# One kernel step, inverse levels two to four: two 32-wide squares per matmul through 64-wide weights with zero quarters

## The chip, the cores and the metric

The kernel runs on 1 core of one Trainium2 chip. The metric is device time in microseconds; before the change the median of 3 runs is 1526.67 us (1525.82 to 1526.74).

## The reference

One inference step of a one-layer hybrid trunk on 16 meta tokens, 1024 prompt frames and 64 sample frames. The layer makes an RMS norm, one input projection, an RWKV-7 head group (8 heads of 64), a sliding-window attention group, one output projection with a residual, and an MLP with squared ReLU. What matters here is the RWKV-7 recurrence, written token by token in the reference:

```python
def wkv_step(S, inp):
    r_t, w_t, k_t, v_t, a_t, b_t = inp
    sa = jnp.einsum('bhij,bhj->bhi', S, a_t)
    S = S * w_t[:, :, None, :] + sa[..., None] * b_t[:, :, None, :] + v_t[..., None] * k_t[:, :, None, :]
    return S, jnp.einsum('bhij,bhj->bhi', S, r_t)
```

Taken over a chunk of 64 tokens at a time, the term with `sa` couples every token of the chunk to the earlier ones, and the chunk's result needs the inverse of a unit triangular 64 x 64 matrix, for each of the 8 heads and each chunk.

## The kernel before

The program is three phases: the input projection, the head groups (`phase_heads`, which calls `tile_heads`), and the output projection with the MLP. Only the middle one is touched. It treats the 1152 token columns as 9 tiles of 128 (`NT`), that is 9 steps j = 0 to 8, each with two chunks (rows 0 to 63 and 64 to 127) of all 8 heads. The loop over steps is unrolled in Python, so every step is its own stretch of instructions. Each engine has its own hand-written list per step (`step(j)` in each engine's function); semaphores tie them together, and the table `SCHEDULE` gives each PSUM bank its next filling. The order of the work around the change is this written order alone.

The inverse is built by doubling, five levels. `Ab[:, 0]` holds the triangular matrices (8 heads side by side, two chunks one above the other). Level l turns inverses of blocks of 2^l rows into inverses of blocks twice as large, by two products: `level_p` (L798, the triangular matrix times the inverse so far, into the bank of `p1` to `p4`), then a mask by VectorE (`products`, L1463, into `Pm`), then `level_t` (L810, `Pm` times the transposed inverse, into `t1` to `t4`). VectorE transposes the result into `Xs` (`turned_x`, L1475) and ScalarE copies it into `XTs` (`inverses`, L1212). Up to level 4 all blocks fit in 32 x 32 squares on the diagonal, so each product of a level is 8 heads x 4 squares = 32 matmuls of 32 rows by 32 columns, the four squares on the four diagonal 32 x 32 quarters of TensorE:

```python
for h in range(8):
    for i in range(4):
        x = X[square[i], h, within[i]] if l == 1 else Xs[square[i], h]
        mm = pe.matmul(out(name)[square[i], 32 * h:32 * h + 32], Ab[square[i], 0, h, within[i]], x, start=True, stop=True)
```

Level 5 joins the two squares of a chunk (`corner_p`, `corner_t`, L823 and L833). The weights of a matmul are its second argument, the moving operand its third. The data are f32: each matmul written leaves two LDWEIGHTS and two MATMUL records in the trace.

Between `level_p` and `level_t` of each level the TensorE list holds other work: at level 2 the attention scores and the value transposes (`scores`, `values`), at level 3 the sum for the key norm (`prep_kk`, L762), at level 4 the group norm's variance (`out_var`, L987). GpSimd starts the inverse of the next step (`inverse_start`, L1661: two ops that mask `Ab` into `XT`) at the end of its list for a step; its next op is `diagonal` (L1658) of the next step. `c_lvl`, loaded once into `lvl`, holds the masks.

Of the kernel before, what the change touches and what calls it, by code (L numbers as in the profile page):

```python
# [12 lines left out]
P = 128  # L13
# [452 lines left out]
def phase_heads(nc, i, o, s):  # L466
# [3 lines left out]
    with ExitStack() as ctx:  # L470
# [10 lines left out]
        tri, lvl, reset, id2 = buf("tri", [P, 2 * 64]), buf("lvl", [P, 225]), buf("reset", [P, 512]), buf("id2", [P, 64])  # L481
# [8 lines left out]
        Xs, XTs, Pm = buf("Xs", [P, 8, 32]), buf("XTs", [P, 8, 32]), buf("Pm", [P, 8, 32])  # L490
# [21 lines left out]
class Setup:  # L512
# [47 lines left out]
    def gpsimd(self, pool):  # L560
        pool.memset(self.v["tiny"][:], 1e-35).then_inc(self.zeroed.sem, 1)
        pool.memset(self.v["Ha"][:], 0.0).then_inc(self.zeroed.sem, 1)
        pool.memset(self.v["vmt"][:], 0.0)
        pool.memset(self.v["vms"][:], 0.0).then_inc(self.zeroed.sem, 1)
        Ab, lvl = self.v["Ab"], self.v["lvl"]
        pool.memset(Ab[:, 1:3], 0.0)
        pool.wait_ge(self.masks_in.sem, 64)
        pool.tensor_copy(Ab[:, 0], self.v["id2"][:].unsqueeze(1).to_broadcast([P, 8, 64]))
        pool.tensor_copy(self.v["P5"][:, :, 32:64], lvl[:, 192:224].unsqueeze(1).to_broadcast([P, 8, 32])).then_inc(self.zeroed.sem, 1)
# [102 lines left out]
def tile_heads(nc, s, v, setup, outp, i, o):  # L672
# [4 lines left out]
    AZ, btok, ktok, vtok, Ab, Ak, X, XT, P5, Xs, XTs, Pm, WU = (  # L677
        v[k] for k in "AZ btok ktok vtok Ab Ak X XT P5 Xs XTs Pm WU".split())
# [10 lines left out]
    xt0_ok, x_ok, diag_ok = sem("xt0_ok", 2), sem("x_ok", 5), sem("diag_ok")  # L689
# [49 lines left out]
    with nc.Block() as block:  # L739
        @block.tensor  # L740
        def _(pe):
# [57 lines left out]
            def level_p(j, l):  # L799

                name = f"p{l}"
                pe.wait_ge(x_ok.sem, x_ok.n(j, l - 1))
                pe.wait_ge(f.read_of(name), f.before(name, j))
                for h in range(8):
                    for i in range(4):
                        x = X[square[i], h, within[i]] if l == 1 else Xs[square[i], h]
                        mm = pe.matmul(out(name)[square[i], 32 * h:32 * h + 32], Ab[square[i], 0, h, within[i]], x, start=True, stop=True)
                mm.then_inc(full(name), 1)

            def level_t(j, l):  # L810
# [6 lines left out]
                for h in range(8):  # L817
                    for i in range(4):
                        xt = XT[square[i], h, within[i]] if l == 1 else XTs[square[i], h]
                        mm = pe.matmul(out(name)[square[i], 32 * h:32 * h + 32], Pm[square[i], h], xt, start=True, stop=True)  # L820
                mm.then_inc(full(name), 1)
# [309 lines left out]
        def _(act):  # L1131
# [80 lines left out]
            def inverses(j, l):  # L1212
# [3 lines left out]
                if l == 4:  # L1216
                    act.activation(XT[:, :, 0:32], t, ACT.Copy, scale=lvl[:, 224:225])
# [151 lines left out]
        def _(dve):  # L1369
# [93 lines left out]
            def products(j, l):  # L1463
# [4 lines left out]
                if l < 5:  # L1468
                    dve.tensor_tensor(Pm[:], src, lvl[:, 32 + 32 * l:64 + 32 * l].unsqueeze(1).to_broadcast([P, 8, 32]),
                                      ALU.mult).then_inc(read(name), 1)  # L1470
# [163 lines left out]
        def _(pool):  # L1634
# [775 lines left out]
def constants():  # L2410
# [7 lines left out]
    squares = [np.tile(m[0:32, 0:32], (4, 1)) for m in lvl[1:]]  # L2418
# [4 lines left out]
        "c_lvl": np.concatenate([lvl[0]] + squares + [r32 == c32, (a[:, None] // 32) % 2 == 0], 1).astype(f),  # L2423
# [50 lines left out]
```

## Time and profile before

| what | value |
|---|---|
| median of 3 runs | 1526.67 us |
| profiled execution, its own time | 1528.93 us |
| its span, first to last instruction | 1527.1 us |
| TensorE busy, share of the span | 1448.3 us, 95% |
| VectorE, ScalarE, GpSimd busy | 47%, 36%, 10% |
| mean granted TensorE clock | 0.984 |
| head groups, from the first level of step 0 to the first matmul of the output projection | 310.10 to 618.93 us |

The profiled execution is 2.3 us (0.15%) above the median of the other runs. The chain that ended last runs in the phases before and after the head groups through TensorE's three-pass products (L106 to L108), which the change does not touch. A busy share is an average: the head groups have to be read by themselves, step by step, since every one of their steps has the same written order.

### The profile page before, as it was taken

To read this page: it belongs to the slowest core of one execution; us is meant where nothing else is said; L and a number is where in the kernel's file an instruction comes from. 1 tells how busy PE (TensorE), PEld (TensorE's weight loads), DVE (VectorE), ACT (ScalarE), POOL (GpSimd) and SP (SyncE) were. 2 spreads that over 40 slices of the span, in tenths; PEclk is the share of its full clock that TensorE was granted. 3 is DMA by queue.
4 is the path that set the end of the run, shared out by engine and by line. 5 is a ranking of instruction groups with operands and counts; after the bars stand their busy time and mean duration, and the time that the engine had idled before them with its cause. 6 is when DMAs were issued, how large, how long until landed. Compare 5 with 4: busy or idle time off the path is not lost.

```text
span 1527.1 us, 38861 instructions
## 1 busy us (share of the span) xinstructions
PE 1448.3 (95%) x16648; PEld 1374.4 (90%) x16648; DVE 722.1 (47%) x1216; ACT 556.2 (36%) x1105; POOL 150.6 (10%) x162
## 2 busy tenths in 40 slices
PE   6999999589989998989999999999999999999998
PEld 5999999567777777879999999999999999999998
DVE  6113333467767776343553344433444334443335
ACT  7442311246666565433433322233222232222321
POOL 3000000123333332221100000000000000000000
PEclk8999999889999999999999999999999999999999
DMA  7121110100000000331111011010111101111003
GB/s 194 37 51 42 41 41 27 27 10 4 5 4 5 4 18 18 108 94 42 56 56 56 28 55 55 27 55 27 55 55 27 55 27 55 55 29 54 27 0 118
DMA packets 82208, 66.67 MB, mean 44 GB/s; under 512 B 14626, under 2 KB 74188, under 8 KB 82092
## 3 DMA queue, kind: packets, MB, share of 16 engines
q1 hardware_dynamic: 80187, 64.36, 14.3%
q8 instruction: 97, 1.59, 0.5%
q10 hardware_dynamic: 1840, 0.53, 0.2%
q14 instruction: 20, 0.16, 0.0%
q0 software_dynamic: 64, 0.03, 0.0%
HBM read 59.52 MB, written 5.44 MB: 43 GB/s over the span
## 4 chain that ended last, share of the span: by engine, by line
PE 50%; DVE 0%; ACT 0%; issue 0%
PE bank L106 16%; PE bank L108 16%; PE bank L107 16%; PE bank L2377 1%; DVE xn L2086 0%; ACT upper L2093 0%; DVE proj L2305 0%; DVE a_low L2099 0%; PE bank L2064 0%; ACT proj L2074 0%; DVE hT L2294 0%; ACT proj L2076 0%; DVE r_low L2099 0%
## 5 line engine op out<-in xcount | busy, mean ns | idle before, releaser
L106 PE MATMUL bank<-upper,w_first 128*128 128x384 f32 (+1 forms) x840 | 276.2, 329 | 4.4 <-DVE a_low L2099 2.9
L108 PE MATMUL bank<-upper,w_first 128*128 128x384 f32 (+1 forms) x840 | 274.7, 327 | 0.0
L2294 DVE TENSOR_TENSOR hT<-hT,bank 128x384 f32<-128x384 f32 (+1 forms) x384 | 198.6, 531 | 122.1 <-PE bank L108 119.6
L106 PE MATMUL bank<-u_hi,dw_hi 128*128 128x384 f32 (+1 forms) x768 | 250.7, 326 | 0.0
L108 PE MATMUL bank<-u_hi,dw_lo 128*128 128x384 f32 (+1 forms) x768 | 250.4, 326 | 0.0
L107 PE MATMUL bank<-u_lo,dw_hi 128*128 128x384 f32 (+1 forms) x768 | 250.2, 326 | 0.0
L2287 DVE TENSOR_TENSOR u_lo<-xn,u_hi 128x320 fp32r<-128x320 f32 (+1 forms) x96 | 51.5, 537 | 294.4 <-ACT u_hi L2249 294.4
L106 PEld LDWEIGHTS bank<-upper,w_first 128*128 128x128 f32 x840 | 158.3, 188 | 5.6 <-DVE a_low L2099 3.2
L106 PE MATMUL bank<-x_hi,w_hi 128*128 128x384 f32 (+1 forms) x480 | 160.5, 334 | 0.3 <-DVE x_lo L336 0.3
L107 PE MATMUL bank<-x_lo,w_hi 128*128 128x384 f32 (+1 forms) x480 | 158.7, 331 | 0.0
L108 PE MATMUL bank<-x_hi,w_lo 128*128 128x384 f32 (+1 forms) x480 | 158.5, 330 | 0.0
L108 PEld LDWEIGHTS bank<-upper,w_first 128*128 128x128 f32 x840 | 158.2, 188 | 0.0
L106 PEld LDWEIGHTS bank<-u_hi,dw_hi 128*128 128x128 f32 x768 | 144.2, 188 | 0.0
L107 PEld LDWEIGHTS bank<-u_lo,dw_hi 128*128 128x128 f32 x768 | 144.2, 188 | 0.0
L108 PEld LDWEIGHTS bank<-u_hi,dw_lo 128*128 128x128 f32 x768 | 144.2, 188 | 0.0
L2231 ACT ACTIVATE dw_hi<-proj 128x1024 fp32r<-128x1024 f32 x32 | 32.2, 1054 | 303.6 <-PE bank L108 303.0
L107 PE MATMUL bank<-r_low,w_first 128*128 128x384 f32 (+1 forms) x420 | 137.7, 328 | 1.5 <-issue 1.5
L107 PE MATMUL bank<-a_low,w_first 128*128 128x384 f32 (+1 forms) x420 | 137.0, 326 | 0.0
L2241 ACT ACTIVATE proj<-bank 128x320 f32<-128x320 f32 (+1 forms) x96 | 45.4, 473 | 210.8 <-PE bank L108 210.8
L106 PEld LDWEIGHTS bank<-x_hi,w_hi 128*128 128x128 f32 x480 | 90.7, 189 | 1.2 <-DVE x_lo L336 0.6
L107 PEld LDWEIGHTS bank<-x_lo,w_hi 128*128 128x128 f32 x480 | 90.7, 189 | 0.7
L244 ACT ACTIVATE proj<-bank 128x384 f32<-128x384 f32 (+3 forms) x60 | 28.6, 478 | 172.1 <-PE bank L108 172.1
(303 smaller groups left out, 2337.0 us busy)
## 6 DMA issues: line engine op xcount, KB each, us to landing
w_stage<-in_w_up SPq DMA_DIRECT2D x32, 512.0 KB, 4.6
proj<-in_w_down SPq DMA_DIRECT2D x32, 512.0 KB, 3.7
proj<-in_x SPq DMA_DIRECT2D x18, 512.0 KB, 5.3
w_stage<-in_w_in SPq DMA_DIRECT2D x16, 512.0 KB, 3.8
w_stage<-in_w_in SPq DMA_DIRECT2D x8, 256.0 KB, 4.4
out_y_prompt<-w_stage SPq DMA_DIRECT2D x4, 512.0 KB, 2.9
w_stage<-in_w_out SPq DMA_DIRECT2D x6, 256.0 KB, 3.1
w_stage<-in_w_out SPq DMA_DIRECT2D x12, 128.0 KB, 3.3
```

Of the source, the lines that this page charges most:

```text
L106: pe.matmul(out, hi, x_hi, start=first, stop=False)
L107: pe.matmul(out, hi, x_lo, start=False, stop=False)
L108: return pe.matmul(out, lo, x_hi, start=False, stop=last)
L244: act.activation(proj[:, bass.ds(u, 1), c:c + n].rearrange("p a n -> p (a n)") if not isinstance(u, int) else proj[:, u, c:c + n], bank[3 ...
L2231: act.activation(dw_hi[:, h], d_stage[:, h], ACT.Copy).then_inc(dwh.sem, 1)
L2241: act.activation(relu[:, e, 0:n], bank[k][:, 0:n], ACT.Relu).then_inc(up_read.sem, 1)
L2287: dve.tensor_tensor(u_lo[:, h, c:c + n], u32[:, e, 0:n], u_hi[:, h, c:c + n].bitcast(F32), ALU.subtract).then_inc(u_lo_ok.sem, 1)
L2294: dve.tensor_tensor(hT[:, m, c:c + n], hT[:, m, c:c + n], bank[dn_bank(b, j)][:, 0:n], ALU.add).then_inc(dn_add.sem, 1)
L2377: mm = pe.transpose(bank[y_bank(t) + m // 4][0:P - lo, P * (m % 4):P * (m % 4) + P], hT[:, m, P * t + lo:P * t + P], ident[:])
```

## The change

In levels 2 to 4 both products use 64 x 64 weights that hold the two 32 x 32 squares of one chunk on their diagonal, with zeros in the other two quarters. One matmul with 64 rows then serves two squares, so a product is 8 heads x 2 chunks = 16 matmuls where it was 32. Level 1 and level 5 stay as they are.

- For `level_p` the weights are a new tile `Ad`, made by GpSimd once per step from `Ab[:, 0]` and a mask `own`, right after the two ops of `inverse_start`; TensorE waits for it ahead of level 2.
- For `level_t` the weights are `Pm`, now [P, 8, 64]: the mask op of VectorE reads each product twice (a broadcast) and writes 512 elements per row instead of 256, the second half zero or the first, by the mask.
- `c_lvl` grows from 225 to 385 columns, one load of 192.5 KB where it was 112.5 KB.

```diff
-        tri, lvl, reset, id2 = buf("tri", [P, 2 * 64]), buf("lvl", [P, 225]), buf("reset", [P, 512]), buf("id2", [P, 64])
+        tri, lvl, reset, id2 = buf("tri", [P, 2 * 64]), buf("lvl", [P, 385]), buf("reset", [P, 512]), buf("id2", [P, 64])
...
-        Xs, XTs, Pm = buf("Xs", [P, 8, 32]), buf("XTs", [P, 8, 32]), buf("Pm", [P, 8, 32])
+        Xs, XTs, Pm, Ad = buf("Xs", [P, 8, 32]), buf("XTs", [P, 8, 32]), buf("Pm", [P, 8, 64]), buf("Ad", [P, 8, 64])
...
-    xt0_ok, x_ok, diag_ok = sem("xt0_ok", 2), sem("x_ok", 5), sem("diag_ok")
+    xt0_ok, x_ok, diag_ok = sem("xt0_ok", 3), sem("x_ok", 5), sem("diag_ok")
...
-                for h in range(8):
-                    for i in range(4):
-                        x = X[square[i], h, within[i]] if l == 1 else Xs[square[i], h]
-                        mm = pe.matmul(out(name)[square[i], 32 * h:32 * h + 32], Ab[square[i], 0, h, within[i]], x, start=True, stop=True)
+                if l == 1:
+                    for h in range(8):
+                        for i in range(4):
+                            mm = pe.matmul(out(name)[square[i], 32 * h:32 * h + 32], Ab[square[i], 0, h, within[i]],
+                                           X[square[i], h, within[i]], start=True, stop=True)
+                else:
+                    if l == 2:
+                        pe.wait_ge(xt0_ok.sem, xt0_ok.n(j, 2))
+                    for h in range(8):
+                        for e in range(2):
+                            mm = pe.matmul(out(name)[chunk[e], 32 * h:32 * h + 32], Ad[chunk[e], h], Xs[chunk[e], h], start=True, stop=True)
...
+                else:
+                    for h in range(8):
+                        for e in range(2):
+                            mm = pe.matmul(out(name)[chunk[e], 32 * h:32 * h + 32], Pm[chunk[e], h], XTs[chunk[e], h], start=True, stop=True)
...
-                if l < 5:
-                    dve.tensor_tensor(Pm[:], src, lvl[:, 32 + 32 * l:64 + 32 * l].unsqueeze(1).to_broadcast([P, 8, 32]),
-                                      ALU.mult).then_inc(read(name), 1)
+                if l == 1:
+                    dve.tensor_tensor(Pm[:, :, 0:32], src, lvl[:, 64:96].unsqueeze(1).to_broadcast([P, 8, 32]), ALU.mult).then_inc(read(name), 1)
+                elif l < 5:
+                    squares = lvl[:, 64 * l - 32:64 * l + 32].rearrange("p (x c) -> p x c", x=2)
+                    dve.tensor_tensor(Pm[:].rearrange("p h (x c) -> p h x c", x=2), src.unsqueeze(2).to_broadcast([P, 8, 2, 32]),
+                                      squares.unsqueeze(1).to_broadcast([P, 8, 2, 32]), ALU.mult).then_inc(read(name), 1)
...
+                pool.tensor_tensor(Ad[:], Ab[:, 0], lvl[:, 288:352].unsqueeze(1).to_broadcast([P, 8, 64]), ALU.mult).then_inc(xt0_ok.sem, 1)
...
+    own = (((a[:, None] % 64) >> 5) == (c >> 5)).astype(f)
+    even = (a[:, None] // 32) % 2 == 0
+    squares = [np.tile(lvl[1][0:32, 0:32], (4, 1))] + [np.tile(m[0:32, 0:32], (4, 2)) * own for m in lvl[2:]]
```

TensorE, the levels 2 to 4 of one step before the change (a count is of matmuls as written; sizes are those of the output; the names are those of the tiles above, `SQ` the squares of the key norm, `PT`, `PTm` attention probabilities):

```order
L807 MATMUL bank<-Xs,Ab 32x32 x32
L863 MATMUL bank<-kst,proj 64x144 x8
L847 MATMUL bank<-ident,proj 128x128 x2
L820 MATMUL bank<-XTs,Pm 32x32 x32
L892 MATMUL bank<-PT,vtk 64x256 x2
L894 MATMUL bank<-PTm,vmt 64x128 x4
L807 MATMUL bank<-Xs,Ab 32x32 x32
L762 MATMUL bank<-SQ,ones_bd 128x512
L820 MATMUL bank<-XTs,Pm 32x32 x32
```

The same place after the change:

```order
L814 MATMUL bank<-Xs,Ad 64x32 x16
L875 MATMUL bank<-kst,proj 64x144 x8
L859 MATMUL bank<-ident,proj 128x128 x2
L832 MATMUL bank<-XTs,Pm 64x32 x16
L904 MATMUL bank<-PT,vtk 64x256 x2
L906 MATMUL bank<-PTm,vmt 64x128 x4
L814 MATMUL bank<-Xs,Ad 64x32 x16
L762 MATMUL bank<-SQ,ones_bd 128x512
L832 MATMUL bank<-XTs,Pm 64x32 x16
```

Nothing has changed its place; each of the six products of levels 2 to 4 has half as many matmuls, and the lines are those of the changed file. GpSimd, from the end of one step's list into the next, before:

```order
L1651 COPY elc<-L 128x8
L1668 TENSOR_TENSOR XT<-Ab,lvl 128x4x64 x2
L1658 TENSOR_TENSOR Tr<-id,elc 128x512
L1638 TENSOR_TENSOR L<-L,Z 128x512
```

And after the change:

```order
L1666 COPY elc<-L 128x8
L1683 TENSOR_TENSOR XT<-Ab,lvl 128x4x64 x2
L1685 TENSOR_TENSOR Ad<-Ab,lvl 128x512
L1673 TENSOR_TENSOR Tr<-id,elc 128x512
L1653 TENSOR_TENSOR L<-L,Z 128x512
```

The new op stands behind the two that make `XT` and ahead of the next step's diagonal.

## Rows read from the trace of the kernel before

**Rows 1.** The page: busy time of each engine, share, instructions.

```profile
PE 1448.3 (95%) x16648; PEld 1374.4 (90%) x16648; DVE 722.1 (47%) x1216; ACT 556.2 (36%) x1105; POOL 150.6 (10%) x162
```

**Rows 2.** Busy time by window, steps 0, 4 and 8, from first level to first level.

```profile
core 0: us, PE busy (x) PEld busy (x) DVE busy (x) ACT busy (x) POOL busy (x), PEclk, DMA share, GB/s
310.10:342.50 32.40, 26.85 (x1020) 22.51 (x1020) 21.80 (x40) 15.36 (x34) 6.42 (x7) 0.89 0.02 4
...
444.94:479.61 34.67, 32.01 (x1087) 25.81 (x1083) 25.95 (x49) 20.82 (x52) 11.79 (x13) 1.00 0.02 5
...
582.94:618.93 35.99, 32.56 (x1008) 25.43 (x1009) 20.49 (x40) 20.17 (x49) 4.93 (x6) 0.91 0.12 37
```

**Rows 3.** PE's waits, steps 1 to 7: us in total, times, longest.

```profile
PE bank L807 <- issue: 7.3, 11, 1.2
PE bank L820 <- issue: 6.5, 7, 1.6
PE bank L847 <- issue: 1.1, 1, 1.1
PE bank L830 <- issue: 1.1, 2, 0.7
```

**Rows 4.** PE's timeline in step 4: start, us, engine, line [idle before <-releaser].

```profile
449.53 0.50 PE L807 MATMUL bank<-Xs,Ab 32*32 32x32 f32 x35 [0.97 <-issue]
...
453.19 0.43 PE L894 MATMUL bank<-PTm,vmt 64*64 64x128 f32 x3 [0.38 <-issue]
453.55 0.75 PE L807 MATMUL bank<-Xs,Ab 32*32 32x32 f32 x64
454.24 1.12 PE L762 MATMUL bank<-SQ,ones_bd 128*128 128x512 f32 x2
455.29 0.70 PE L820 MATMUL bank<-XTs,Pm 32*32 32x32 f32 x58
457.24 0.26 PE L820 MATMUL bank<-XTs,Pm 32*32 32x32 f32 x6 [1.24 <-issue]
```

**Rows 5.** DMA queues, 440 to 475 us: packets, MB, share of 16 engines.

```profile
q8 instruction: 9, 0.15, 1.9%
```

**Rows 6.** Busy time by window, parts of step 4, columns as in rows 2.

```profile
444.94:448.11 3.17, 3.17 (x139) 2.13 (x135) 2.91 (x9) 2.67 (x4) 0.81 (x1) 1.00 0.03 8
448.11:462.08 13.97, 11.38 (x435) 8.00 (x434) 8.07 (x14) 9.86 (x27) 1.27 (x1) 1.00 0.02 5
462.08:468.26 6.18, 6.18 (x154) 5.69 (x153) 5.33 (x13) 4.09 (x9) 4.22 (x5) 1.00 0.01 3
468.26:476.83 8.57, 8.51 (x299) 7.47 (x299) 6.86 (x12) 3.82 (x15) 4.06 (x5) 1.00 0.02 5
476.83:479.61 2.78, 2.78 (x73) 2.52 (x65) 2.78 (x6) 0.38 (x1) 1.43 (x3) 1.00 0.02 6
```

**Rows 7.** PE's timeline in step 4, matmuls on two quarters at once.

```profile
462.08 0.69 PE L830 MATMUL bank<-Xs,Ab 32*32 32x32 f32 x32
462.71 1.15 PE L904 MATMUL bank<-vtok,w_stage 64*64 64x64 f32 x32
463.79 1.12 PE L841 MATMUL bank<-XTs,P 32*64 32x32 f32 x32
464.84 0.66 PE L774 MATMUL bank<-ident,bh 128*128 128x128 f32 x4
```

**Rows 8.** VectorE's groups, steps 1 to 7: count | busy us, mean ns | idle.

```profile
L1469 DVE TENSOR_TENSOR Pm<-bank,lvl 128x256 f32<-128x256 f32 x28 | 11.8, 421 | 19.8 <-PE bank L807 19.5
...
L1439 DVE TENSOR_TENSOR proj<-bank,proj 128x512 f32<-128x512 f32 x7 | 4.8, 681 | 0.0
```

**Rows 9.** GpSimd's timeline at the end of step 4.

```profile
476.59 1.43 POOL L1668 TENSOR_TENSOR XT<-Ab,lvl 128x256 f32<-128x256 f32 x2 [3.83 <-DVE Ab L1447]
479.37 1.05 POOL L1658 TENSOR_TENSOR Tr<-id,elc 128x512 f32<-128x512 f32 x1 [1.35 <-PE bank L966]
```

**Rows 10.** PE's waits in step 0: us in total, times, longest.

```profile
PE bank L820 <- DVE Pm L1469: 2.0, 2, 1.5
```

**Rows 11.** PE's waits in step 8: us in total, times, longest.

```profile
PE bank L820 <- DVE Pm L1469: 2.5, 1, 2.5
```

More of the change, by code:

```diff
@@ L568, in gpsimd @@
         pool.tensor_copy(Ab[:, 0], self.v["id2"][:].unsqueeze(1).to_broadcast([P, 8, 64]))
-        pool.tensor_copy(self.v["P5"][:, :, 32:64], lvl[:, 192:224].unsqueeze(1).to_broadcast([P, 8, 32])).then_inc(self.zeroed.sem, 1)
+        pool.tensor_copy(self.v["P5"][:, :, 32:64], lvl[:, 352:384].unsqueeze(1).to_broadcast([P, 8, 32])).then_inc(self.zeroed.sem, 1)
     def weights(self, dve):
@@ L676, in tile_heads @@
     ARs, Bt, Kt, bh, kh, Z2, L2, enL, SQ, KE, BB, RK, elc = (v[k] for k in "ARs Bt Kt bh kh Z2 L2 enL SQ KE BB RK elc".split())
-    AZ, btok, ktok, vtok, Ab, Ak, X, XT, P5, Xs, XTs, Pm, WU = (
-        v[k] for k in "AZ btok ktok vtok Ab Ak X XT P5 Xs XTs Pm WU".split())
+    AZ, btok, ktok, vtok, Ab, Ak, X, XT, P5, Xs, XTs, Pm, Ad, WU = (
+        v[k] for k in "AZ btok ktok vtok Ab Ak X XT P5 Xs XTs Pm Ad WU".split())
     Tr, Qm, Ha, Hb, Hs, Hp, ys, yq = (v[k] for k in "Tr Qm Ha Hb Hs Hp ys yq".split())
@@ L816, in level_t @@
                 pe.wait_ge(f.read_of(name), f.before(name, j))
[L817 to L820, printed above, removed]
+                if l == 1:
+                    for h in range(8):
+                        for i in range(4):
+                            mm = pe.matmul(out(name)[square[i], 32 * h:32 * h + 32], Pm[square[i], h, 0:32],
+                                           XT[square[i], h, within[i]], start=True, stop=True)
+                else:
+                    for h in range(8):
+                        for e in range(2):
+                            mm = pe.matmul(out(name)[chunk[e], 32 * h:32 * h + 32], Pm[chunk[e], h], XTs[chunk[e], h], start=True, stop=True)
                 mm.then_inc(full(name), 1)
@@ L1216, in inverses @@
                 if l == 4:
-                    act.activation(XT[:, :, 0:32], t, ACT.Copy, scale=lvl[:, 224:225])
+                    act.activation(XT[:, :, 0:32], t, ACT.Copy, scale=lvl[:, 384:385])
                 act.activation(XTs[:], t, ACT.Copy).then_inc(read(f"t{l}"), 1)
@@ L1467, in products @@
                 src = out(name)[:, 0:256].rearrange("p (h c) -> p h c", c=32)
-                if l < 5:
-                    dve.tensor_tensor(Pm[:], src, lvl[:, 32 + 32 * l:64 + 32 * l].unsqueeze(1).to_broadcast([P, 8, 32]),
-                                      ALU.mult).then_inc(read(name), 1)
+                if l == 1:
+                    dve.tensor_tensor(Pm[:, :, 0:32], src, lvl[:, 64:96].unsqueeze(1).to_broadcast([P, 8, 32]), ALU.mult).then_inc(read(name), 1)
[3 more added lines that the diff above has]
+                                      squares.unsqueeze(1).to_broadcast([P, 8, 2, 32]), ALU.mult).then_inc(read(name), 1)
                 else:
@@ L2417, in constants @@
     r32, c32 = (a % 32)[:, None], np.arange(32)[None, :]
-    squares = [np.tile(m[0:32, 0:32], (4, 1)) for m in lvl[1:]]
+    own = (((a[:, None] % 64) >> 5) == (c >> 5)).astype(f)
+    even = (a[:, None] // 32) % 2 == 0
+    squares = [np.tile(lvl[1][0:32, 0:32], (4, 1))] + [np.tile(m[0:32, 0:32], (4, 2)) * own for m in lvl[2:]]
     return {
@@ L2422, in constants @@
         "c_tri": np.concatenate([r < c, r <= c], 1).astype(f),
-        "c_lvl": np.concatenate([lvl[0]] + squares + [r32 == c32, (a[:, None] // 32) % 2 == 0], 1).astype(f),
+        "c_lvl": np.concatenate([lvl[0]] + squares + [own, r32 == c32, even], 1).astype(f),
         "c_reset": np.tile((np.arange(512) % 64 != 0).astype(f), (P, 1)),
```

## The prediction

> **What bounds the kernel now.** I read the page first: TensorE is busy 95% of the span [rows 1]. That is a mean over three phases, so I went on to busy time by window, one window per step of the head groups [rows 2]. Steps 1 to 7 run from 342.50 to 582.94, that is 34.35 us each; in step 4 TensorE is busy 32.01 of 34.67 us, VectorE 25.95, ScalarE 20.82. So TensorE bounds these steps, and 2.66 us of it is idle. Step 0 and step 8 are different: they lack some of the work or have other work, and their mean clock is 0.89 and 0.91.
>
> Next, what ends TensorE's idle time in steps 1 to 7 [rows 3]. Every line of that view reads "issue", in which TensorE waits for no engine; the four largest make 16.0 us, three small ones another 1.4, together 17.4 us in 23 stalls. Nearly all of it lies inside levels 2 to 4. The timeline shows where [rows 4]: in the middle of a row of equal matmuls TensorE stops for about a microsecond and goes on. Between the restart at 453.19 and the one at 457.24 it started 3 + 64 + 2 + 58 = 127 matmuls, each with a weight load of its own, 254 instructions. The queue that loads instructions brings 0.15 MB in 9 loads in 35 us [rows 5], 16 KB every 3.9 us. The restarts at 449.53, 453.19 and 457.24 are 3.66 and 4.04 us apart. I read this so: TensorE's instructions come in blocks of about 127 matmuls with their loads, a block takes 3.7 to 4.0 us to come after the one before it was begun, and a stretch that uses a block up faster waits. Levels 2 to 4 and what lies among them start 435 matmuls in 13.97 us [rows 6], stalls included; without the stalls it would be near 40 per us, where the loads allow some 33.
>
> **The change part by part.** It halves the matmuls of six products per step: 64 records become 32 each, 192 matmul records and as many loads less in each step, 1.5 blocks of 8.6. It does not halve their time.
>
> *What a product costs.* Now: from 453.55 to 454.24, 0.69 us for 64 records on four quarters of the array [rows 4]. The new form is not in this trace, but the rows next to it are [rows 7]. Each of these has 32 records on two quarters, and the next group's start shows its time: L830 with 32 x 32 weights takes 0.63 us; L904 with 64 x 64 weights and 64 moving columns 1.08; L841 with 64 weight columns on 32 rows and 32 moving columns 1.05. L841 has half the moving columns of L904 and takes the same time, so what counts there is the 64 columns of weights. The new product has 64 columns of weights and 32 moving columns on two quarters. Bounds are 0.63 and 1.08; I take L841's 1.05, which is nearest. So a product takes 0.36 to 0.37 us longer, and six take **2.2 us longer per step**. The Trainium skill (page "TensorE: Matmul & The Clock Gate", section on LDWEIGHTS) also says that a load's time goes by columns and not by rows, and puts 64 columns at 53 ns; by an estimate from that page 16 loads in turn on a quarter would make 0.85 us a product, and the time of the whole would be some 11 us less than by L841's row, which I prefer because it is a measurement of this kernel.
>
> *What the stalls give back.* 17.4 us in 23 stalls is 2.5 us per step. The profile's idle time starts when the last matmul's 0.2 us have run out, so each stall is some 0.2 us longer than it looks, 0.65 us per step more. Of this sum of 3.1 us, 16.0 parts in 17.4 lie on lines of these levels or just among them: 2.9 us per step. After the change that stretch has 435 - 192 = 243 matmuls in 10.8 + 2.2 = 13.0 us (10.8 is 13.97 less three stalls of 0.97, 0.38 and 1.24 and their hidden parts), 19 per us, far under 33. No block can be late there, so the 2.9 us go. **Late next** is the other dense stretch, from 468.26 over the step's end to level 2 of the next step: 299 + 73 + 139 = 511 matmuls in 14.52 us, 35 per us [rows 6]. At 3.7 to 3.85 us a block it wants 14.9 to 15.5 us, 0.4 to 1.0 more than it has; but it enters with a block that came during the slow stretch before it (154 matmuls in 6.18 us), and today it pays little. I charge 0.15 us per step, bounds 0 and 0.7. Steps 1 to 7: 2.2 - 2.9 + 0.15 = -0.55 us each, **-3.9 us** in all (bounds -6.7 and 0).
>
> *The mask.* It writes 512 elements instead of 256. The 256-element mask takes 421 ns; a VectorE op of 512 elements that also reads PSUM takes 681 [rows 8]. So +0.26 us, three times per step. In steps 1 to 7 no wait of TensorE for VectorE was found. At level 3 TensorE has 1.05 us of other work between the product and its second half (454.24 to 455.29 [rows 4]), and the mask needs 0.2 us of the last matmul's tail and 0.68, so it stays covered by L762; if that cover were gone it would cost 0.26 us each time. VectorE has 8.7 us idle in step 4, and its next ops in the list wait for TensorE anyway. In step 0 the mask is waited for [rows 10]; there I charge 2 x 0.26. In step 8 once [rows 11], 0.26.
>
> *GpSimd's new op.* Twice the elements of one of the two ops that make 1.43 us together [rows 9], hence 1.05 (a 512-element op in the same rows) to 1.43 us. It fits in the 1.35 us in which GpSimd waits before L1658; at worst it delays L1658 by 0.1 us, and its result is needed a step later. Level 2 comes 3.17 us after level 1 begins [rows 6], and the new tile is ready about when level 1 begins, so the added wait of TensorE ends at once and nothing queues behind it. The larger load of `lvl` is one transfer among those at the start of the phase; I charge nothing, and if it were late it could cost 0.3 us once.
>
> *Steps 0 and 8.* Here TensorE is held by the chain of levels more than by instruction loads, so the longer products count in full. Step 0: 2.2 + 0.5 for masks, less 0.8 of stalls in its levels, plus 0.2 because part of it runs at half clock, +2.1 us (bounds +1 and +3.5). Step 8: 2.2 + 0.3 - 0.9 + 0.2 = +1.8 (bounds +1 and +2.5).
>
> **The sum** is -3.9 + 2.1 + 1.8 = 0.0 us. The profiled execution's 1528.93 stays 1528.9; it stands 2.3 us above the median of the runs, so I forecast **1526.7 us** for the median. The three parts nearly cancel: 20 us more TensorE work in nine steps against 20 us fewer stalls. With the bounds of the terms the forecast's own range is 1522 to 1533, and 1519.5 where a product comes out a little cheaper than L841.
>
> **The rivals.**
>
> *A: the wider product is no slower than the narrow one.* If only the number of matmuls counted, as L830's 0.63 us for 32 records suggests, the product would cost 0.42 us less than I took: 54 x 0.42 = 22.7 us, **1504 us**. Against it: L841 and L904 have the same number and take 1.05 and 1.08. Chance 0.07.
>
> *B: the stalls are not instruction loads and stay.* Then the 20 us of added TensorE time come on top: 54 x 0.37, **1546.6 us**. The Trainium skill (page "Runtime: NRT & Kernel Launch", section "Instruction fetch mechanics") gives blocks of 256 instructions, which the trace bears out, and says that their loading is mostly hidden by the pace of issue; by that rule the stalls would have another cause. For the rule: I see the loads only as queue traffic. Against it: stalls without a releaser, 254 instructions and one block's time apart. Chance 0.05.
>
> *C, the other side: the mask comes onto the path.* The place is the gap between the two products of levels 2, 3 and 4. The mask's input is read twice through a broadcast, and a VectorE op on this pattern is in no row. It decides from 0.85 us on: 1.05 us of cover less 0.2. At twice the 681 ns, 1.36 us, each level would wait 0.5 us, 27 times: +13.8, **1540 us**. For it: in steps 0 and 8 the mask is waited for already. Against it: 681 ns is what an op with 512 outputs takes here, whatever it reads. Chance 0.06.
>
> That the change does not do what it says I exclude: the lists of TensorE show 16 matmuls in place of 32 in each of the six products.
>
> **How the numbers follow.** A measurement of this kernel can tell about 0.2%, 3.1 us, from no change. The forecast has 0.82. Within it 20% fall over 3.1 us below (terms at their good bounds), 20% over 3.1 us above (the dense stretch at the step's end takes over the stalls, or steps 0 and 8 cost more), 60% between. Faster: 0.07 + 0.16 = 0.23. Slower: 0.05 + 0.06 + 0.16 = 0.27. Same: 0.50. The range of 1519.5 to 1533 leaves out the three rivals, 0.18, and little of the forecast.
>
> **What would show it.** In the profile after: the six products at 1.05 us each from start to next start; TensorE's "issue" idle time in steps 1 to 7 down from 17 us to under 4, with none in levels 2 to 4; 7 loads of 16 KB per step in place of 9, and over 4.5 us apart; the mask at 0.68 us; steps 1 to 7 near 33.8 us, step 0 near 34.5, step 8 near 37.8. I am wrong if the products take 0.7 us (rival A), if "issue" stalls stay where they are (B), or if TensorE waits for `Pm` in the middle steps (C).

## The result, and the profile after

The forecast was 1526.7 us, between 1519.5 and 1533.0. Measured: 1545.3 us (median of 4 runs, 1535.56 to 1549.38) against 1526.7 before, a ratio of 1.0112 [1.0076, 1.0148]: slower, and outside the range. Two more measurements, each beside its own runs of before, gave 1.0059 [1.0034, 1.0085] and 1.0047 [1.0024, 1.0071]. So the loss is 0.5 to 1.1%, 5 to 19 us. The runs also lie further apart than those of any other kernel here: the twelve of the second measurement run from 1526.0 us (mean granted clock 0.984) to 1545.2 (0.970).

The profiled execution took 1535.56 us, 6.6 over that of before. Its page, TensorE's busy time (compare [rows 1]) and the queue that loads instructions (packets, MB, share):

```profile
PE 1472.1 (96%) x14920; PEld 1403.6 (92%) x14920; DVE 725.8 (47%) x1216; ACT 557.3 (36%) x1105; POOL 160.5 (10%) x171
...
q8 instruction: 83, 1.36, 0.4%
```

TensorE has fewer instructions and more busy time. The steps tell more: busy time by window, from first level to first level, columns as in [rows 2]. Here are step 0, steps 2 and 5, steps 1 to 7 together, and step 8.

```profile
310.40:353.84 43.44, 37.44 (x829) 32.96 (x829) 21.93 (x40) 15.75 (x34) 7.80 (x9) 0.69 0.01 3
...
386.97:420.85 33.88, 33.18 (x895) 27.43 (x891) 26.12 (x49) 21.00 (x52) 13.02 (x14) 1.00 0.01 4
...
487.94:520.67 32.73, 32.73 (x894) 27.25 (x891) 26.05 (x49) 20.88 (x52) 13.00 (x14) 1.00 0.01 4
...
353.84:587.06 233.22, 229.97 (x6218) 190.84 (x6215) 181.83 (x336) 147.00 (x366) 90.51 (x92) 1.00 0.03 8
...
587.06:625.95 38.89, 35.65 (x817) 28.77 (x817) 21.19 (x41) 20.36 (x49) 5.79 (x6) 0.87 0.11 36
```

Steps 1 to 7 make 233.22 us where they made 240.44: 7.2 us gained, and the page's mean hides it. Step 0 takes 43.44 in place of 32.40 us, **11.0 lost**. Step 8 takes 38.89 in place of 35.99, 2.9 lost. Together +6.7 us, the difference of the two executions.

Step 0's column PEclk says what happened: 0.69. Cut where the clock changes, before the change and after it:

```profile
310.10:314.60 4.50, 2.43 (x193) 2.10 (x194) 3.20 (x8) 2.98 (x4) 0.00 (x0) 1.00 0.02 4
314.60:321.40 6.80, 5.73 (x196) 3.60 (x196) 1.30 (x3) 2.79 (x7) 0.00 (x0) 0.50 0.02 5
321.40:342.50 21.10, 18.69 (x647) 16.82 (x636) 17.30 (x29) 9.59 (x25) 6.42 (x7) 1.00 0.02 4
```

```profile
310.40:315.00 4.60, 2.53 (x160) 2.28 (x160) 3.20 (x8) 3.08 (x4) 0.66 (x1) 1.00 0.02 4
315.00:342.30 27.30, 25.78 (x324) 22.27 (x322) 9.75 (x17) 9.26 (x19) 1.27 (x1) 0.50 0.01 2
342.30:353.84 11.54, 9.13 (x352) 8.41 (x349) 8.98 (x16) 3.41 (x13) 5.88 (x7) 1.00 0.02 5
```

In both, TensorE goes to half speed (1.2 GHz) some 4.6 us into the step, after the same three waits for VectorE. Before, it is back at 2.4 GHz after 6.8 us. After the change it stays at half for 27.3 us, although it is busy 94% of that time. If half of the 20.5 us more at half speed is lost, that is 10.2 of the 11.0 us, by estimate. The second profile of the change (experiment 9 below) bears the estimate out: 6.8 us less at half clock than here, and a step 0 that is 3.2 us shorter (40.25 against 43.44 us).

What the prediction said of steps 1 to 7 can be read off too. TensorE's waits there (total, times, longest; before: [rows 3]):

```profile
PE bank L827 <- issue: 1.1, 1, 1.1
PE bank L807 <- issue: 0.5, 1, 0.5
PE bank L814 <- issue: 0.3, 1, 0.3
PE bank L966 <- issue: 0.3, 1, 0.3
PE bank L969 <- issue: 0.2, 1, 0.2
PE bank L963 <- issue: 0.2, 1, 0.2
```

17.4 us of "issue" have become 2.6, and none is a wait for `Pm`. The new products in step 4, TensorE's timeline as in [rows 4]:

```profile
464.17 1.12 PE L832 MATMUL bank<-XTs,Pm 64*64 64x32 f32 x32
465.22 0.66 PE L774 MATMUL bank<-ident,proj 128*128 128x128 f32 x4
465.71 0.60 PE L774 MATMUL bank<-ident,AR 128*128 128x128 f32 x4
466.24 1.12 PE L814 MATMUL bank<-Xs,Ad 64*64 64x32 f32 x32
467.29 1.13 PE L999 MATMUL bank<-yq,ones_bd 128*128 128x512 f32 x2
```

From 464.17 to 465.22 and from 466.24 to 467.29: 1.05 us each. The mask and GpSimd's new op by their lines (min/median/max in ns), and the instruction loads of steps 1 to 7:

```profile
L1484 DVE TENSOR_TENSOR Pm<-bank,lvl x27: 684/692/692, 315.1 to 608.7; 128x512 f32<-128x512 f32 x27
...
L1685 POOL TENSOR_TENSOR Ad<-Ab,lvl x9: 1267/1273/1282, 308.8 to 585.7; 128x512 f32<-128x512 f32 x9
```

```profile
q8 instruction: 49, 0.80, 1.4%
```

0.69 us for the mask, 1.27 for the op, 7 loads of 16 KB per step.

### The profile page after: what moved, and what is told of

Read it like the earlier page. It is cut to its first block and busy times, and to the rows that moved or that the text cites. A ratio compares the mean times of both kernels' runs of the same rounds, so it can differ in the third digit from the quotient of the medians.

```text
span 1533.8 us, 35414 instructions
## 1 busy us (share of the span) xinstructions
PE 1472.1 (96%) x14920; PEld 1403.6 (92%) x14920; DVE 725.8 (47%) x1216; ACT 557.3 (36%) x1105; POOL 160.5 (10%) x171
## 5 line engine op out<-in xcount | busy, mean ns | idle before, releaser
L2247 ACT ACTIVATE dw_hi<-proj 128x1024 fp32r<-128x1024 f32 x32 | 32.2, 1053 | 303.7 <-PE bank L108 303.0
```

The costliest lines, as they stand in the source:

```text
L2247: act.activation(dw_hi[:, h], d_stage[:, h], ACT.Copy).then_inc(dwh.sem, 1)
```

## The experiments

**Theory.** The loss is half clock in step 0 (and some in step 8), which the new products prolong because they multiply fewer moving columns for the same loading of weights. In records, a product before loads 64 times 32 weight columns and moves 64 times 32 columns; a new one loads 32 times 64 and moves 32 times 32: as many weight columns, half the moving columns. **Rivals.** The longer mask and its hand-offs keep the clock down; the half clock of step 0 was a chance of one execution; the longer runs lose in the middle steps.

The variants are made from the changed kernel, with the form of a product and the width of the mask chosen by step and level. `p` is `level_p`, `t` is `level_t`; a narrow product has its 256-element mask, whose columns are appended to `lvl`. GpSimd's op stays in all variants.

```diff
-                if l == 1:
+                if not WIDE_P(j, l):
...
-                if l == 1:
+                if not WIDE_T(j, l):
...
+                            c = within[i] if WIDE_M(j, l) else slice(0, 32)
+                            mm = pe.matmul(out(name)[square[i], 32 * h:32 * h + 32], Pm[square[i], h, c], xt, start=True, stop=True)
```

All runs in one table. "Ratio" is to the runs of before beside it, with its interval; steps in us, from each kernel's profile; "half" is the half-clock stretch of step 0 (in the two filler kernels a later stretch of the step).

| no. | kernel | median us (range) | ratio | step 0 | half | steps 1-7, mean | step 8 |
|---|---|---|---|---|---|---|---|
| | before, as shown | 1526.7 | 1 | 32.4 | 6.8 | 34.35 | 36.0 |
| | the change, first time | 1545.3 (1535.6-1549.4) | 1.0112 [1.0076, 1.0148] | 43.4 | 27.3 | 33.32 | 38.9 |
| 1 | p and t wide, steps 1-7 | 1517.5 (1514.2-1521.2) | 0.9926 [0.9908, 0.9945] | 31.9 | 6.8 | 32.97 | 35.1 |
| 2 | p and t wide, step 0 | 1540.7 (1537.3-1546.6) | 1.0083 [1.0061, 1.0104] | 40.3 | 20.5 | 34.69 | 35.1 |
| 3 | change, columns sent twice | 1523.9 (1517.8-1530.6) | 0.9967 [0.9952, 0.9982] | 34.2 | 6.8 | 33.39 | 34.3 |
| 4 | wide mask and `Ad` only | 1530.2 (1525.6-1532.2) | 1.0008 [0.9995, 1.0020] | 31.7 | 6.8 | 34.55 | 35.6 |
| 5 | as 1, step 8 sent twice | 1519.1 (1515.1-1520.7) | 0.9954 [0.9940, 0.9969] | 30.5 | 6.8 | 33.10 | 35.7 |
| 6 | as 1, filler in step 0 | 1522.5 (1514.0-1529.7) | 0.9987 [0.9969, 1.0006] | 35.8 | 10.2 | 33.20 | 34.7 |
| 7 | change, filler in step 0 | 1524.0 (1518.9-1525.5) | 0.9987 [0.9972, 1.0002] | 36.1 | 10.2 | 33.41 | 38.4 |
| 8 | before, half the columns in step 0 | 1531.2 (1523.3-1537.5) | 1.0037 [1.0020, 1.0054] | 38.0 | 23.9 | 34.30 | 34.0 |
| 9 | the change again | 1530.6 (1526.0-1545.2) | 1.0059 [1.0034, 1.0085] | 40.3 | 20.5 | 33.22 | 38.7 |
| 10 | p and t wide, step 8 | 1524.9 (1521.4-1529.4) | 1.0002 [0.9988, 1.0016] | 31.0 | 6.8 | 33.81 | 37.1 |
| 11 | t wide, steps 1-7 | 1520.2 (1514.2-1524.0) | 0.9968 [0.9952, 0.9983] | 31.6 | 6.8 | 33.66 | 35.1 |
| 12 | p wide, steps 1-7 | 1512.6 (1509.2-1514.6) | 0.9919 [0.9899, 0.9939] | 31.1 | 6.8 | 32.25 | 33.7 |
| 13 | p wide, all steps | 1516.9 (1511.7-1521.2) | 0.9927 [0.9902, 0.9951] | 34.1 | 10.2 | 32.41 | 35.8 |
| 14 | as 1, again | 1517.8 (1514.8-1521.7) | 0.9947 [0.9929, 0.9965] | 31.4 | 10.2 | 33.15 | 35.0 |
| 15 | p of levels 2 and 4 wide, steps 1-7 | 1513.3 (1508.7-1515.8) | 0.9911 [0.9883, 0.9940] | 31.1 | 6.8 | 32.54 | 35.2 |
| 16 | as 12, again | 1514.2 (1511.3-1516.8) | 0.9916 [0.9889, 0.9944] | 32.2 | 10.2 | 32.60 | 35.3 |
| 17 | the change, third time | 1532.5 (1528.1-1546.1) | 1.0047 [1.0024, 1.0071] | 40.3 | 20.5 | 33.28 | 38.7 |
| 18 | as 2, again | 1535.6 (1533.0-1540.7) | 1.0055 [1.0036, 1.0074] | 40.3 | 20.5 | 34.53 | 35.6 |

Numbers 1 to 4, 5 to 8, 9 to 12, 13 to 16, and 17 and 18 ran together, in sessions whose medians of before are 1529.2, 1525.0, 1525.3, 1525.6 and 1527.3. A ratio may be compared across them, a time less so.

### Where the loss is

1. The new products in steps 1 to 7 alone.

```diff
+WIDE_P = lambda j, l: 2 <= l <= 4 and 1 <= j <= 7
+WIDE_T = lambda j, l: 2 <= l <= 4 and 1 <= j <= 7
+WIDE_M = lambda j, l: 2 <= l <= 4 and 1 <= j <= 7
```

> The new products in steps 1 to 7 only; steps 0 and 8 keep the 32 x 32 products and the 256-element mask. Theory (the loss is step 0 and step 8, where the new products leave TensorE at half clock): step 0 back at 32.4 us and step 8 at 36.0, steps 1 to 7 at 33.3 each, so 1526.7 - 7.2 = 1519.5 us, between 1518 and 1522, with a spread between runs as small as before the change. Rival (the runs at 1543 to 1549 us have half-clock stretches inside steps 1 to 7 as well): over 1525 us, with a spread of several us.

1517.5 us, 11.7 under the runs of before beside it and just under the 1518 to 1522 expected, with half clock in steps 0 and 8 as long as before the change (6.8 us each). The theory holds. The rival of half clock inside the middle steps falls: this profile shows none between 321.9 and 581.4 us, and the runs keep within 7 us.

2. The new products in step 0 alone (`j == 0`).

> The new products in step 0 only. Theory: TensorE at half clock from about 315 us for some 27 us, step 0 near 43 us, so 1526.7 + 11 = 1537 to 1538 us, and where the half clock lasts longer more, up to 1550, since the runs of the changed kernel spread by 14 us. Rival (the half-clock stretch of step 0 in the one profile was a chance of that execution): 1528 to 1530 us, the products' own 2 us and masks.

11.4 us over before, from one step of nine. The half clock in step 0 is 20.5 us long, short of the 27 expected and three times the 6.8 of before. It is no chance of one execution: in the ten profiles here whose step 0 has the 32 x 32 products alone, all 32 columns and no filler, this stretch is 6.8 us (eight) or 10.2 us (experiments 14 and 16); in the five with both products wide there (the change three times, experiments 2 and 18) it is 20.5 us (four) or 27.3.

4. The change without its products.

```diff
+WIDE_P = lambda j, l: False
+WIDE_T = lambda j, l: False
+WIDE_M = lambda j, l: 2 <= l <= 4
```

> The 32 x 32 products everywhere, but the mask of 512 elements at levels 2 to 4 and GpSimd's new op: the change without its products. Theory: the mask costs 0.26 us in the two waits of step 0 and one of step 8, under 1 us in all, and the half clock in step 0 lasts 6.8 us as before: 1526.5 to 1528 us. Rival (the longer hand-offs between TensorE and VectorE keep the clock down in step 0): step 0 near 43 us and 1535 us or more.

No difference from before: mask, hand-offs and GpSimd's op are not the cause.

10. The new products in step 8 alone (`j == 8`).

> The new products in step 8 only. Theory: the two half-clock stretches of before there (6.8 us) become 10 us, and the products cost their 2.2 us less the stalls: step 8 near 38.9 us as in the changed kernel, 1 to 5 us over before. Together with the new products in step 0 only (11.4 us over) this should give the loss of the changed kernel, with 7 times 1.0 to 1.5 us of gain in steps 1 to 7 taken off. Rival (step 8 is where the changed kernel's slow runs lose): 6 us or more over before.

Step 8 takes 37.1 us, under the 38.7 to 38.9 of the changed kernel; its half clock is 6.8 us, where I expected 10, and the whole time does not differ from before (1.0002), where I expected 1 to 5 us more. So the loss in step 8 shows in the profiles and not in a time.

9, 17 and 18. The change twice more, and step 0 alone beside it.

> The changed kernel itself, in the same session as the next three and with a second profile. Theory (half clock in steps 0 and 8, of a length that differs from run to run): 10 to 20 us over before, a spread between runs of over 8 us, steps 1 to 7 again near 33.3 us each, and the half-clock stretch of step 0 from about 315 us on, 14 to 41 us long. Rival (half-clock stretches in the middle steps make the slow runs): steps 1 to 7 with half-clock stretches of their own, over 34 us each.

> The changed kernel a third time, beside the kernel with the new products in step 0 alone. Theory (the loss is the half clock in step 0, of a length that differs from run to run and session to session; steps 1 to 7 give 7 to 11 us back; step 8 costs 0 to 3): 5 to 13 us under the kernel with step 0 alone, and 3 to 19 us over before.

> The new products in step 0 only, once more. Theory: 9 to 18 us over before, with a half clock in step 0 of 14 us or more. Rival (the changed kernel loses by something that only shows when all steps have the new products): 11 us or less over before while the changed kernel in the same session is slower than it.

By the medians the change loses 5 us in both sessions, under the 10 to 20 expected in 9, and step 0 alone 8.3 in the second, just under the 9 to 18 expected. The two medians lie 3.1 us apart, under the 5 to 13 expected, but the two profiled executions add up: the change is 6.0 us shorter than step 0 alone (1529.14 against 1535.13), with 8.7 us less in steps 1 to 7 and 3.0 more in step 8. That nothing else is needed is shown for these executions. For the slowest runs it is not: in 9 and 17 those over 1540 us have a mean clock of 0.970 to 0.974 where the others have 0.974 to 0.984, so more half clock, but none was profiled, and in which step it lies stays open.

### What keeps the clock down

3. The change with its moving operand read twice, the second copy written to the unused half of the bank.

```diff
-                            mm = pe.matmul(out(name)[chunk[e], 32 * h:32 * h + 32], Ad[chunk[e], h], Xs[chunk[e], h], start=True, stop=True)
+                            twice = out(name)[chunk[e]].rearrange("p (x h c) -> p x h c", x=2, h=8)[:, :, h]
+                            mm = pe.matmul(twice, Ad[chunk[e], h], Xs[chunk[e], h].unsqueeze(1).to_broadcast([64, 2, 32]), start=True, stop=True)
```

(and the same in `level_t`.)

> The changed kernel, each product of levels 2 to 4 with its 32 moving columns sent twice (the second copy goes to the unused half of the bank): weight loads, instructions and masks as in the change, twice the moving columns. Theory (the clock follows how many columns TensorE multiplies, and a product's time follows its 64 columns of weights): products stay at 1.05 to 1.1 us at full clock, the half clock in step 0 ends some 7 to 10 us after it began, step 0 near 36 us, so about 1526 - 7 + 5 = 1524 us, between 1519 and 1530. Rival (it follows the share of time that TensorE is kept busy, waits included, or the load instructions): as the changed kernel, 1535 to 1550 us.

Twice the multiplying, the same loads, instructions and mask. Step 0 in two windows, the first with all of its half clock, and one of its products at full clock:

```profile
310.69:319.10 8.41, 6.14 (x194) 5.38 (x194) 3.89 (x9) 3.22 (x4) 0.65 (x1) 0.59 0.02 4
319.10:344.89 25.79, 22.27 (x641) 19.71 (x638) 18.10 (x31) 12.11 (x30) 7.61 (x8) 1.00 0.02 3
...
321.95 1.15 PE L835 MATMUL bank<-XTs,Pm 64*64 64x64 f32 x32
323.03 0.66 PE L774 MATMUL bank<-ident,proj 128*128 128x128 f32 x4
```

A product takes 1.08 us (321.95 to 323.03), the half clock ends after 6.8 us, and the kernel is 5.3 us faster than before. All twelve runs have a mean granted clock of 0.985 to 0.992, above every run of the change (0.969 to 0.984). In this profile the half clock begins 1.6 us into the step and not 4.6; it does so in experiments 14 and 16 too, where it lasts 10.2 us, so the early start does not seem to be what makes it short.

8. The other way round: the kernel before, half the columns in step 0.

```diff
+                            n = 16 if j == 0 and l > 1 else 32
+                            mm = pe.matmul(out(name)[square[i], 32 * h:32 * h + n], Ab[square[i], 0, h, within[i]], x[:, 0:n], start=True, stop=True)
```

(and the same in `level_t`.)

> The kernel before the change, but in step 0 each 32 x 32 product of levels 2 to 4 moves 16 of its 32 columns (the other half of each of these products is left out). As many weight loads and instructions as before the change, as few columns as in the new form. Theory (columns): the half clock in step 0 lasts longer than 6.8 us, 10 to 27 us, and the time is 2 to 10 us over that of before. Rival (loads and instructions, or the share of time TensorE is busy): 6.8 us at half clock as before, the same time as before within 1.5 us.

The half clock lasts 23.9 us, longer than in any of the ten profiles with 32 columns, and the kernel is 0.37% slower, with TensorE's list as long as before. Its busy time by window at half clock, the first 6.8 us and the rest, and one of its products there:

```profile
313.10:319.90 6.80, 6.23 (x235) 4.16 (x223) 1.42 (x4) 3.29 (x7) 0.00 (x0) 0.50 0.02 5
319.90:337.00 17.10, 16.55 (x297) 15.28 (x295) 8.51 (x15) 6.89 (x13) 1.64 (x2) 0.50 0.01 3
```

```profile
318.88 1.05 PE L831 MATMUL bank<-XTs,Pm 32*32 32x16 f32 x64
319.87 1.11 PE L774 MATMUL bank<-ident,proj 128*128 128x128 f32 x4
```

A product of 16 columns takes 0.99 us at half clock (318.88 to 319.87). In the kernel before, the same product with 32 columns, also at half clock:

```profile
320.50 1.06 PE L820 MATMUL bank<-XTs,Pm 32*32 32x32 f32 x64
321.49 0.66 PE L774 MATMUL bank<-ident,proj 128*128 128x128 f32 x4
```

0.99 us too (320.50 to 321.49). TensorE's rhythm is the same, and it was no less busy in the first 6.8 us (6.23 us, before the change 5.73); the columns multiplied differ, and the numbers in them. In experiment 3 the numbers are those of the change and the stretch is short all the same. So what goes with a long stretch in these runs is fewer moving columns per load of weights, not more instructions or loads and not more idle time. Both experiments change the columns read and the results written together, so the two are not told apart, and each rests on one profile and the times of its twelve runs.

6 and 7. Filler: four matmuls in TensorE's waits of step 0, with the rest of step 0 narrow (6) or wide (7).

```diff
+                if j == 0 and l <= 3:
+                    n = 512 if l == 1 else 256
+                    pe.matmul(out(name)[:, 0:n], ones_bd[:], wa[:, 0:n], start=True, stop=True)
                 pe.wait_ge(x_ok.sem, x_ok.n(j, l - 1))
...
+                if j == 0 and l == 1:
+                    pe.wait_ge(f.read_of(name), f.before(name, j))
+                    pe.matmul(out(name)[:], ones_bd[:], wa[:], start=True, stop=True)
```

> The new products in steps 1 to 7, 32 x 32 in steps 0 and 8, and in step 0 four matmuls of 512 or 256 columns whose result nobody reads, put into TensorE's four waits for VectorE ahead of levels 1 to 3. Theory (the half clock in step 0 comes from too few columns in those waits): no half-clock stretch in step 0, 6.8 us of it turn into 3.4 us of gain, step 0 near 29 us; 3 us under the same kernel without them, about 1514 us here. Rival (the clock falls in step 0 for another reason): same half-clock stretch, and the four matmuls cost up to 1 us where they are longer than the waits, 1517 to 1519 us.

> The changed kernel (new products in all steps) with the same four idle matmuls in step 0. Theory: TensorE enters the levels of step 0 at full clock; at full clock the new products move columns twice as fast as at half clock, and as in steps 1 to 7 they hold the clock they found; step 0 near 31 to 32 us, about 12 us under the changed kernel, 1520 to 1526 us. Rival (the new products let the clock fall in step 0 by themselves, however it stands before): step 0 at 38 to 44 us, 1533 us or more.

Both theories fail in part. The stretch at 315 us is gone, but the clock falls at 325.1 (6) and 323.5 us (7) instead, for 10.2 us, and step 0 takes 36 us. In 7 that still saves what the change had lost. In 6 it costs 3.4 us against experiment 5 of the same session, which has the same steps 0 to 7 without filler, and its timeline shows a stall for instructions just ahead of the fall:

```profile
321.84 0.74 PE L835 MATMUL bank<-XTs,Pm 32*32 32x32 f32 x63 [0.52 <-DVE Pm L1489]
324.12 0.21 PE L835 MATMUL bank<-XTs,Pm 32*32 32x32 f32 x1 [1.54 <-issue]
324.26 1.29 PE L768 MATMUL bank<-RK,rk_bd 128*128 128x128 f32 x8
325.48 1.07 PE L849 MATMUL bank<-Xs,Ab 32*32 32x32 f32 x32
```

In 7 there is no such stall ahead of the fall at 323.5, only a wait of 0.79 us for `Pm` that ends at 322.43. Why the clock falls there is open.

5. Step 8 wide again, columns sent twice.

> The 32 x 32 products in step 0, the new products in steps 1 to 7, and in step 8 the new products with their moving columns sent twice. Theory (columns multiplied keep the clock up): no half clock in step 8 in most executions, step 8 near 34.3 us where the kernel with the new products in steps 1 to 7 alone had 35.1; so some 0.8 us under that kernel, about 1516.5 us here. Rival (step 8 falls to half clock whatever the columns): step 8 at 37 to 39 us, 1520 us or more.

A miss: its half clock is shorter, 3.4 us where experiment 1 has 6.8, but step 8 took 35.7 us where that has 35.1, and by the ratios the whole is no better than experiment 1.

### How many wide products pay

11 and 12. Only the second, or only the first product of levels 2 to 4, steps 1 to 7.

```diff
+WIDE_P = lambda j, l: False
+WIDE_T = lambda j, l: 2 <= l <= 4 and 1 <= j <= 7
+WIDE_M = lambda j, l: 2 <= l <= 4 and 1 <= j <= 7
...
+WIDE_P = lambda j, l: 2 <= l <= 4 and 1 <= j <= 7
+WIDE_T = lambda j, l: False
+WIDE_M = lambda j, l: False
```

> In steps 1 to 7 only the second product of levels 2 to 4 is in the new form (and the mask that feeds it), the first is 32 x 32; steps 0 and 8 as before the change. Three of six products per step save the 0.37 us that the wider form costs, 1.1 us per step; the dense part has 339 matmuls in some 11.9 us, 28 per us, under the 33 that the instruction loads allow. Theory (stalls are gone as soon as the rate is under that of the loads): about 7 us less than the new form for both products in steps 1 to 7, 15 to 19 us under before, steps 1 to 7 near 32 us. Rival (the stalls come back elsewhere, since a whole step still needs 7.8 blocks of 3.7 to 4.0 us, 29 to 31 us in a step of 32): no better than the new form for both, 8 to 11 us under before.

> The other half: in steps 1 to 7 only the first product of levels 2 to 4 is in the new form (GpSimd's mask), the second is 32 x 32 and VectorE's mask stays at 256 elements. The same number of matmuls as with the second product alone. Theory (only the number of instructions and the weight columns count): within 2 us of that kernel. Rival (where in the level the dense stretch lies counts, or VectorE's wider mask): 3 us or more apart from it.

They differ by 7.6 us, so more than the count matters. Experiment 11 is 5.1 us under before, where the theory had 15 to 19 and the rival 8 to 11. With the first product wide, steps 1 to 7 take 32.25 us each, the best here. TensorE's waits of these steps in experiment 12:

```profile
PE bank L829 <- issue: 1.5, 2, 1.3
PE bank L967 <- issue: 0.9, 1, 0.9
PE bank L808 <- DVE X L1474: 0.7, 1, 0.7
```

With the second product wide, 5.5 us of stalls remain, and after one of 1.37 us step 4 has a half-clock stretch (449.7 to 459.9 us) and takes 38.5 us; the other six steps take 32.85. Experiment 11's timeline:

```profile
447.33 0.25 PE L808 MATMUL bank<-Xs,Ab 32*32 32x32 f32 x3 [1.37 <-issue]
...
451.64 1.07 PE L808 MATMUL bank<-Xs,Ab 32*32 32x32 f32 x64
```

In the profiles steps 1 to 7 take 9.8 us more in 11 than in 12: 3.1 of it are stalls and some 5 the half clock, by half of its 10.2 us. Why the stalls come back with the one and not with the other I have not settled.

13 to 16. First product wide in all steps (13); both in steps 1 to 7 again (14); the first of levels 2 and 4 (15); the first of all three again (16).

```diff
+WIDE_P = lambda j, l: l in (2, 4) and 1 <= j <= 7
```

> The first product of levels 2 to 4 in the new form in all nine steps, the second 32 x 32 everywhere: half as many wide products in step 0 as the change has. Theory (the fewer columns per time, the longer the half clock of step 0): step 0 between the 31 to 32 us of the 32 x 32 products and the 40 to 43 of the change, half clock there over 6.8 and under 20 us in the profile; 3 to 8 us over the same kernel with steps 1 to 7 alone, so 1516 to 1521 us. Rival (the clock in step 0 falls only when both products are wide): within 2 us of that kernel.

> The kernel with both products in the new form in steps 1 to 7, once more, beside the next two. Theory: 8 to 11 us under before, with steps 1 to 7 near 33.0 us each.

> The first product of levels 2 and 4 alone in the new form, steps 1 to 7: two wide products of six, 371 matmuls in some 11.6 us of the dense part, 32 per us, just at what the loads allow. Theory (a wide product costs 0.34 us, and more than is needed to get under the rate of the loads only costs): 0.34 us per step less TensorE time than with three, but some stalls back; within 3 us of the kernel with three. Rival (the stalls come back in full): 6 us or more over it, and half-clock stretches in the middle steps as before the change.

> The kernel with the first product of levels 2 to 4 in the new form in steps 1 to 7, once more. Theory: 10 to 14 us under before and 3 to 6 us under the kernel with both products in steps 1 to 7, steps 1 to 7 near 32.3 us each. Rival (its first measurement had a good session): no difference from that kernel.

Side by side: six wide products per step 1517.8 us, three 1514.2, two 1513.3. Two already take the mean of steps 1 to 7 from 34.35 us before to 32.54, three to 32.60 (32.25 in experiment 12). With six it is 33.15, so the last three seem only to add their cost. In the time that gain is small: 3.6 us here, but by the ratios only 0.07% between experiments 1 and 12. Two and three are not told apart. Three wide products in step 0 as well (13 against 16) add 2.7 us to the median, a little under what I expected, but the intervals of the two ratios overlap. Step 0 is 34.1 us there against 32.2, between none and six, and its half clock is 10.2 us in both, so this pair does not show that three wide products prolong it.

The version to keep is that of experiments 12, 15 and 16: first product wide, steps 1 to 7, 0.8 to 0.9% faster than before and, by the ratios, 1.3 to 2% faster than the change.

## Why the prediction was wrong

**The step that failed** is "plus 0.2 because part of it runs at half clock", in the term of step 0. I had read the mean clock of 0.89 there [rows 2] and carried the 6.8 us of half clock over as a fixed stretch. It is not fixed: the change itself made it 20.5 or 27.3 us long in the three profiles, and step 0 went up by 8 to 11 us where I had +2.1, bounds +1 and +3.5. In experiment 3, where all six products of step 0 are wide and its half clock lasts 6.8 us, step 0 went up by 1.8 us, near the +2.1: the other terms of step 0 were about right. Of the 27.3 us TensorE was busy 25.78, so the profile's busy share gave no sign of it. No rival covered it either: A, B and C are about a product, a stall and a wait. That B's 1546.6 us lies near the first median is chance, for its stalls did not stay. The Trainium skill (page "TensorE: Matmul & The Clock Gate", section "Terms") puts the price of throttled time at the throttled part of it, here one half; the trace about agrees, 3.2 us for 6.8 us between the first two profiles of the change.

**Products: right.** 1.05 us, as the nearest row [rows 7] said.

**Stalls: right.** 2.6 us of "issue" left where under 4 was forecast, 7 loads per step, and the stretch that was late next pays little (0.3 us of it, at L814, is inside level 2, where I had said none). The reading as instruction loads is borne out in the main. With 1080, 1016 and 888 matmul records per step the profiles of before, experiment 15 and experiment 1 have 17.4, 4.3 and 0.6 us of "issue"; but the two forms with 984 have 2.4 (12) and 5.5 (11), so the count is not all, and no run changed the loading by itself. Two small readings were off and change nothing: the view of before has 24 stalls and not 23, and 1.6 of the 16.0 us lie in levels 1 and 5 (one stall of L807, two of L830).

**Steps 1 to 7: right in sign, short in size.** -7.2 us against -3.9, beyond the bound of -6.7. Idle time fell by about what I had, 17.4 to 2.6. TensorE's busy time rose by 7.8 us (222.21 to 229.97) where my terms gave some 11: 15.4 for the products less 4.2 of the hidden 0.2 us per stall. Part of the missing 3 us is a cost of before that I had left out, 1.7 us by estimate, and the rest is open. A stall of 1.64 us in step 6 was followed by 3.4 us at half clock, gone after the change (timeline, then busy time by window):

```profile
521.54 0.32 PE L820 MATMUL bank<-XTs,Pm 32*32 32x32 f32 x15 [1.64 <-issue]
521.82 0.65 PE L892 MATMUL bank<-PT,vtk 128*64 128x256 f32 x4
522.40 0.78 PE L894 MATMUL bank<-PTm,vmt 64*64 64x128 f32 x8
523.11 1.08 PE L807 MATMUL bank<-Xs,Ab 32*32 32x32 f32 x64
...
522.80:526.20 3.40, 3.40 (x76) 1.53 (x76) 1.24 (x3) 1.78 (x4) 0.00 (x0) 0.50 0.02 5
```

**Mask and GpSimd: right.** 0.69 and 1.27 us against 0.68 and 1.05 to 1.43; no wait for `Pm` in steps 1 to 7, and experiment 4 prices the two at nothing that can be measured.

**Step 8:** +2.9 against +1.8, bounds +1 and +2.5. Its half clock was 10.2 us in place of 6.8, the same omission at a smaller size.

**The sum.** Profiled: +11.0 - 7.2 + 2.9 = +6.7, forecast +2.1 - 3.9 + 1.8 = 0. The range had no term that varies from run to run, and the median of the first measurement lies another 9.7 us above its own profiled run. The two later medians, 1530.6 and 1532.5 us, lie inside the range, and their profiled executions (1528.90 and 1529.14 us) nearly meet the 1528.9 of the forecast. That is luck and not the sum: there step 0 rose by 7.9 us and steps 1 to 7 fell by 7.9 and 7.5, each far from its term, and the 2.7 that step 8 added was taken back by the phases before and after, which the change does not touch.

## What to carry to other kernels

Where the granted clock is under 1.0 in a stage, ask what the change does to the clock before pricing anything else there: here a form with fewer moving columns per weight load cost more through the clock (10.2 of 11.0 us in step 0, by estimate) than through its own time (2.2 us), and TensorE's busy share did not show it. A stage that is unrolled lets each step have its own form; in this kernel the form with fewer instructions pays where TensorE stalls for them at full clock, only as many as remove the stalls, and not in the first step. In the last step it showed no cost in the time by itself (experiment 10).

## What was not expected of the hardware

At half clock a product of 64 records takes 0.99 us with 16 or with 32 moving columns, so its time does not go by them there; that they are hidden behind the loading of weights is how I read it. At full clock sending a wide product's columns twice cost only 0.03 us (1.08 in place of 1.05).

The half clock does not cost every form the same. The 32 x 32 product takes 0.69 us at full clock and 0.99 at half, 0.30 more; the wide one 1.05 and 1.85 (322.20 to 324.05 in the first profile of the change), 0.80 more:

```profile
322.20 1.92 PE L832 MATMUL bank<-XTs,Pm 64*64 64x32 f32 x32
324.05 1.11 PE L774 MATMUL bank<-ident,proj 128*128 128x128 f32 x4
```

TensorE stayed at half speed for 27 us while busy 94% of the time. And a stall for instructions can cost more than its own length. In steps 1 to 7 of all profiles there are nine stretches at half clock, 3.4 to 10.2 us long, and each begins 0.9 to 2.7 us after a stall of 1.2 to 1.6 us. Not every such stall is followed by one: of the eleven of 1.37 us or more in these steps five were, and the longest, 1.99 us (experiment 18), was not.
